# Half of an expert-coefficient build placed among the query and pick steps of the second pass

**Trace summary.** The page is one execution under the profiler, slowest core; times in us unless marked ns, Lnnn a source line. Parts: engine busy times, 40 slices in busy tenths (PEclk is TensorE's granted clock), DMA queues, the critical chain, the costliest instruction groups (busy, mean ns, idle before and its releaser), DMA issues.

```text
span 2333.9 us, 18378 instructions
## 1 busy us (share of the span) xinstructions
PE 1801.5 (77%) x5999; PEld 1243.6 (53%) x5999; DVE 1608.5 (69%) x3483; ACT 375.3 (16%) x878; POOL 905.6 (39%) x787
## 2 busy tenths in 40 slices
PE   5969809978878689310066799999996599999999
PEld 2445704456666245210066566666665566666666
DVE  0562895967676559999999755565658976666664
ACT  1231002122213110000066200000007620000000
POOL 0000014644453535553533545454441354454442
PEclk9958958957767789655578899999998799999999
DMA  4503237996775687664733899999993479999998
GB/s 152 162 0 132 103 137 238 330 304 208 231 257 175 207 307 254 197 196 136 235 109 108 310 409 409 409 409 409 409 407 130 144 275 409 409 409 409 409 409 337
DMA packets 229799, 623.81 MB, mean 267 GB/s; under 512 B 62591, under 2 KB 71059, under 8 KB 229696
## 3 DMA queue, kind: packets, MB, share of 16 engines
q0 software_dynamic: 110592, 402.70, 47.0%
q1 hardware_dynamic: 118248, 216.79, 25.4%
q10 hardware_dynamic: 864, 3.15, 0.3%
HBM read 611.75 MB, written 11.04 MB: 267 GB/s over the span
## 4 chain that ended last, share of the span: by engine, by line
PE 44%; DVE 19%; ACT 2%; DMA 1%; issue 1%; POOL 0%; ACTq 0%; SPq 0%; PEldq 0%; DVEq 0%
PE ps L1165 38%; DVE rows L1777 7%; PE ps L1151 3%; PE ps L1094 1%; DVE arena L1807 1%; DVE arena L1812 1%; PE ps L1114 1%; ACT arena L1454 1%; DVE arena L1825 1%; DVE arena L1717 1%; DVE arena L1713 1%; DVE arena L1692 1%; DVE arena L1699 1%; DVE h_rows L1807 1%; DVE arena L1693 1%
## 5 line engine op out<-in xcount | busy, mean ns | idle before, releaser
L860 POOL DMA_INDIRECT rows<-in_peer_u_dram,idx x640 | 774.9, 1211 | 1272.0 <-DVE dots L1777 830.4
L1777 DVE CUSTOM_DVE_ANT_0 rows<-rows,h_rows 128x1024 f32<-128x1024 f32 x640 | 763.9, 1224 | 265.3 <-DMA rows<-in_peer_u_dram,idx 260.8
L1165 PE MATMUL ps<-arena 128*128 128x512 f32 x2048 | 883.0, 594 | 9.6 <-DMA arena<-in_peer_v_dram 6.9
L1165 PEld LDWEIGHTS ps<-arena 128*128 128x128 f32 x2048 | 604.8, 295 | 286.1 <-issue 11.0
L1825 DVE SCALAR_TENSOR_TENSOR arena<-rows,dots,arena 128x1024 f32<-128x1024 f32 x128 | 164.4, 1285 | 86.6 <-DMA rows<-in_peer_v_dram,idx 86.1
L924 PE MATMUL ps<-arena 128*128 128x512 f32 x400 | 177.7, 603 | 1.4 <-DVE arena L1567 1.4
L860 POOL DMA_INDIRECT rows<-in_peer_v_dram,idx x128 | 126.6, 989 | 126.3 <-DVE arena L1825 107.3
L1151 PE MATMUL ps<-arena 128*128 128x128 f32 x688 | 114.7, 322 | 62.2 <-ACT arena L1454 62.2
L1114 PE MATMUL ps<-arena 128*128 128x256 f32 (+1 forms) x512 | 156.5, 464 | 2.3 <-ACT arena L1393 2.3
L1151 PEld LDWEIGHTS ps<-arena 128*128 128x128 f32 x688 | 101.8, 228 | 74.2 <-issue 74.2
L1633 DVE SCALAR_TENSOR_TENSOR arena<-arena 128x128 f32<-128x128 f32 (+1 forms) x360 | 129.4, 435 | 0.8
(11 more groups left out here) (179 smaller groups left out, 1512.5 us busy)
## 6 DMA issues: line engine op xcount, KB each, us to landing
arena<-in_peer_v_dram SPq DMA_DIRECT2D x256, 512.0 KB, 6.8
arena<-in_w_in_dram SPq DMA_DIRECT2D x10, 2048.0 KB, 9.2
arena<-in_peer_wq_dram SPq DMA_DIRECT2D x8, 2048.0 KB, 10.2
rows<-in_peer_u_dram,idx POOLq DMA_INDIRECT x640, 9.1
arena<-in_w_out_dram SPq DMA_DIRECT2D x4, 2048.0 KB, 9.3
arena<-in_cache_k_dram SPq DMA_DIRECT2D x64, 128.0 KB, 7.3
arena<-in_cache_v_dram SPq DMA_DIRECT2D x32, 256.0 KB, 4.3
arena<-in_x_prompt_dram SPq DMA_DIRECT2D x8, 512.0 KB, 9.1
```

Of the source, the lines that this page charges most:

```text
L860: nc.gpsimd.indirect_dma_start(rows[:, (row + k) % SLOTS, :], None, table[0], bass.IndirectOffsetOnAxis(ap=idx[:, n * GRP + k:n * GRP + k ...
L1165: ins = pe.matmul(bank(2 * s + half), coefs[:, s, :, i], vring[:, n % VRING, 512 * half:512 * (half + 1)], start=(i == 0), stop=False, ski ...
L1777: v.tensor_tensor_reduce(rows[:, r % SLOTS, :], rows[:, r % SLOTS, :], h_rows[:, e % 2, :], 1.0, 0.0, ALU.mult, ALU.add, dots[:, n * GRP + ...
```

**Old kernel.**

| | before |
|---|---|
| median of 3 runs | 2330.2 us (2327.92 to 2332.88) |
| the profiled execution | 2335.86 us |
| its span in the profile | 2333.9 us |
| mean granted TensorE clock | 0.855 of full speed |
| TensorE busy (PE) | 1801.5 us, 77% |
| VectorE busy (DVE) | 1608.5 us, 69% |
| ScalarE busy (ACT) | 375.3 us, 16% |
| GpSimd busy (POOL) | 905.6 us, 39% |

**Task.**

```python
qh = (xb @ peer_wq).reshape(PEER_TOKEN_BLOCK, PEER_HEADS, 2, PEER_HALF)
s = jnp.einsum('thcd,ckd->thck', qh, peer_keys)
sv, si = lax.top_k(s, PEER_TOPK)                      # 16 of 128 keys, for 8 heads x 2 halves
cand = sv[:, :, 0, :, None] + sv[:, :, 1, None, :]
top_s, pos = lax.top_k(cand.reshape(..., 256), PEER_TOPK)
eidx = ...                                            # 8 x 16 = 128 picked experts of 16384
g = jax.nn.softmax(top_s, axis=-1)
u = jnp.take(peer_u, eidx, axis=0)
act = jax.nn.gelu(jnp.einsum('thkd,td->thk', u, xb), approximate=False)
vv = jnp.take(peer_v, eidx, axis=0)
return jnp.einsum('thk,thkd->td', g * act, vv)
```

**Change tried.** The split, the turn of the picks and the 32 quads of tile e = 0 are placed among the query, pick step and pick items of the second pass, evenly over these 46 places, behind the item of each place. Its coefficient matrix lies where the caches, the keys and the values were; the buffers of the trunk are laid out in another order for that. For this tile ScalarE scales all four arrays of a quad instead of three. Its first copy waits until the second pass's results are stored. The 32 quads of e = 1 stay after the last pick step, with one dots group after each four.

```diff
-BUILD_SHARE = (8, 16)
+BUILD_SHARE = (4, 16)
...
+    begin = out.index(("fence", "out", 1))
+    assert out.index(("coef", 0)) < begin
+    places = [i for i, it in enumerate(out) if i > begin and it[0] in ("query", "pickstep", "pick")]
+    built, mixed = 0, []
+    for i, it in enumerate(out):
+        mixed.append(it)
+        if i == begin:
+            mixed += [("split", 0), ("turnpicks", 0)]
+        if i in places:
+            upto = QUADS * (places.index(i) + 1) // len(places)
+            mixed += [("quad", 0, q) for q in range(built, upto)]
+            if built < QUADS == upto:
+                mixed.append(("quadend",))
+            built = upto
+    assert built == QUADS
+    out = mixed
...
-        for e in DENSE[G]:
+        for e in DENSE[G][1 - G:]:
             for q in range(QUADS):
                 out.append(("quad", e, q))
...
-    for e in DENSE[0]:
-        out += [("split", e), ("turnpicks", e)]
+    out += [("split", 1), ("turnpicks", 1)]
     build(0)
...
+        cache_all = trunk_sb([P, 16, 512])
         kT = trunk_sb([P, CC, NT * P])
         v_sb = trunk_sb([P, NT, AW])
...
+        late_xy = [one_hots(t) for t in (dense_sb(8 * P), dense_sb(8 * P), h_rows[:, 1, :])]
...
+        early_xy = [one_hots(t) for t in (dense_sb(8 * P), dense_sb(8 * P), mflat[:, 0:8 * P])]
...
                 if it[0] == "turnpicks":
-                    nc.scalar.copy(picksT[:, it[1] % 2, :, :].rearrange("p w t -> p (w t)"),
+                    if it[1] == 0:
+                        act.wait_ge(v_out, 16 * (DEC_B + NT - 1))
+                        wait_pass_stored(act, 1)
+                    nc.scalar.copy(picks_of(it[1]).rearrange("p w t -> p (w t)"),
...
-                for t in range(BY_ACT):
-                    y = xy[m % XQ][:, 1, t, :]
-                    ins = nc.scalar.mul(y, y, picksT[:, e % 2, 2, 4 * q + t:4 * q + t + 1])
+                for t in range(BY_ACT if e else 4):
+                    y = one_hot_slot(it)[:, 1, t, :]
+                    ins = nc.scalar.mul(y, y, picks_of(e)[:, 2, 4 * q + t:4 * q + t + 1])
```

More of the change, by code:

```diff
@@ L287, in trunk_sb @@
             return part.rearrange("p (a b c) -> p a b c", a=shape[1], b=shape[2])
+        cache_all = trunk_sb([P, 16, 512])
         kT = trunk_sb([P, CC, NT * P])
         v_sb = trunk_sb([P, NT, AW])
[L291 to L298, removed]
         convS = trunk_sb([P, CC, DEC_B * (HIST + DEC_T)]).rearrange("p c (b w) -> p c b w", b=DEC_B)
         kc_more = trunk_sb([P, 2, 512])
+        convP = trunk_sb([P, CC, HIST + SEQ])
+        g2_bc = trunk_sb([P, D])
+        mixT_all = trunk_sb([P, DC * TMAX])
+        hT_all = trunk_sb([P, DC * TMAX])
+        q_or_top = trunk_sb([P, CC * TMAX])
+        wbuf = trunk_sb([P, 2, DC, 512])
+        work = trunk_sb([P, 4096])
         ident = sb("ident", [P, P])
@@ L364, in trunk, with one_hots, picks_of, one_hot_slot @@
         vring = dense_sb(VRING * D).rearrange("p (a d) -> p a d", a=VRING)
-        xy = [t.rearrange("p (w t k) -> p w t k", w=2, t=4) for t in (dense_sb(8 * P), dense_sb(8 * P), h_rows[:, 1, :])]
+        def one_hots(part):
+            return part.rearrange("p (w t k) -> p w t k", w=2, t=4)
+        late_xy = [one_hots(t) for t in (dense_sb(8 * P), dense_sb(8 * P), h_rows[:, 1, :])]
         y_last = dense_sb(D)
-        picksT = dense_sb(2 * 3 * P).rearrange("p (s w t) -> p s w t", s=2, w=3)
+        late_picks = dense_sb(2 * 3 * P).rearrange("p (s w t) -> p s w t", s=2, w=3)
+        o3 = P * NKEY
+        early_picks = dense_sb(3 * P).rearrange("p (w t) -> p w t", w=3)
+        early_xy = [one_hots(t) for t in (dense_sb(8 * P), dense_sb(8 * P), mflat[:, 0:8 * P])]
+        assert o3 <= 16 * 512 + 2 * NT * 512 + 4 * 8 * 46 + 1024 + 4 * 542 + 1024
+        def picks_of(e):
+            return late_picks[:, e % 2, :, :] if e else early_picks
+        def one_hot_slot(it):
+            return (late_xy if it[1] else early_xy)[quads.index(it) % XQ]
         xs = work[:, 0:2 * D].rearrange("p (a d) -> p a d", a=2)
@@ L379, in trunk @@
         lnr = work[:, CC * TMAX:CC * TMAX + TMAX]
-        qh = mflat[:, 0:2 * TMAX].rearrange("p (a t) -> p a t", a=2)
-        rest = mflat[:, 2 * TMAX:2 * TMAX + 3 * P].rearrange("p (a t) -> p a t", a=3)
+        qh = mflat[:, 8 * P + 7 * P:8 * P + 7 * P + 2 * TMAX].rearrange("p (a t) -> p a t", a=2)
+        rest = mflat[:, 8 * P + 7 * P + 2 * TMAX:DC * TMAX].rearrange("p (a t) -> p a t", a=3)
         x_third = kT[:, :, :].rearrange("p c t -> p (c t)")[:, 0:D]
@@ L1150, in quad @@
                 for t in range(4):
-                    ins = pe.matmul(b[:, t * P:(t + 1) * P], xy[m % XQ][:, 0, t, :], xy[m % XQ][:, 1, t, :],
+                    ins = pe.matmul(b[:, t * P:(t + 1) * P], one_hot_slot(it)[:, 0, t, :], one_hot_slot(it)[:, 1, t, :],
                                     start=(t == 0), stop=True, skip_group_check=True)
@@ L1804, in make_quad @@
                     dve.wait_ge(build_mm, built(quads[m - XQ]))
-                x, y = xy[m % XQ][:, 0, :, :], xy[m % XQ][:, 1, :, :]
-                first, second, c = (picksT[:, e % 2, w, t0:t0 + 4] for w in range(3))
+                x, y = one_hot_slot(it)[:, 0, :, :], one_hot_slot(it)[:, 1, :, :]
+                first, second, c = (picks_of(e)[:, w, t0:t0 + 4] for w in range(3))
                 v.tensor_tensor(x, second.unsqueeze(2).to_broadcast([P, 4, P]),
                                 iota_f[:, :].unsqueeze(1).to_broadcast([P, 4, P]), ALU.is_equal)
-                for t in range(BY_ACT, 4):
+                by_act = BY_ACT if e else 4
+                for t in range(by_act, 4):
                     v.tensor_scalar(y[:, t, :], iota_f[:, :], first[:, t:t + 1], c[:, t:t + 1],
                                     ALU.is_equal, ALU.mult)
-                v.tensor_tensor(y[:, 0:BY_ACT, :], first[:, 0:BY_ACT].unsqueeze(2).to_broadcast([P, BY_ACT, P]),
-                                iota_f[:, :].unsqueeze(1).to_broadcast([P, BY_ACT, P]),
+                v.tensor_tensor(y[:, 0:by_act, :], first[:, 0:by_act].unsqueeze(2).to_broadcast([P, by_act, P]),
+                                iota_f[:, :].unsqueeze(1).to_broadcast([P, by_act, P]),
                                 ALU.is_equal).then_inc(xy_made, 1)
```

**Effect.** Run time went up by 2.9%.

| | before | after |
|---|---|---|
| median | 2329.1 us (2326.5 to 2332.9, 4 runs) | 2397.4 us (2393.0 to 2400.7, 4 runs) |
| ratio, 95% interval | | 1.0291 (1.0266 to 1.0316) |
| span in the profile | 2333.9 us | 2398.4 us |
| mean granted TensorE clock | 0.855 | 0.845 |
| TensorE busy | 1801.5 us | 1831.3 us |

The change makes the kernel 68 us slower, although VectorE has 6 us less to do. To see where, the span is cut in three: from the end of the second pass's trunk to the last pick step, from there to the first streamed chunk, and the rest. The lines give the busy time by stretch, first before, then after. The columns are the length, the busy time of PE, PEld, DVE, ACT and POOL, the granted clock, the DMA share and GB/s.

A forecast was written before the change was run, and what follows sets the result against it. VectorE was taken to set the pace where the change acts. From 2330 us, 17 us saved and 38 us of new waits gave 2330 - 17 + 38 = 2351 us; predicted 2350 us, range 2316 to 2372 us.

The forecast's parts named there:

- The other way that the prediction held possible: Query stretch: dots groups cover nearly all new waits, loss under 8 us, time about 2318 us; chance of faster 0.22.
- The build stretch after the last pick step gives back 53 us: Build stretch: 32 quads less at about 1.36 us, with most idle time between, about 51 us; picks' second turn another 2.
- The moved quads cost VectorE 42 us where it is already full, and idle time absorbs 6 of them: Earlier stretch: 32 quads at about 1.3 us add 42 us on VectorE; idle time at gathers near 1100 us absorbs perhaps 6.
- The sum of these steps, 17 us saved: Build stretch and moved quads together, before the new wait: 53 - 42 + 6 = 17 us saved.
- The quad delays the next scores by a new wait: Among the queries: VectorE waits for scores behind TensorE's quad and next query, 3 to 5 us at some ten of fifteen, 38 us.
- The way from VectorE's quad to the ranking of the next scores: Per query: ScalarE 1.6, TensorE's quad 1.4, query 5.3, scores 0.8 us; 9 us or more with hand-overs, longer at lower clock.
- What VectorE has to fill the way with: During that way, VectorE has only one or two groups of four dots, 4.7 us each.
- The count: Among the second pass's queries: some ten of the fifteen lose 3 to 5 us each.

**Why the prediction was wrong in size and right in direction.**

**The measured outcome and its cause.** The kernel took 2397.4 us instead of 2329.1, 2.9% more; the prediction was 2350 us, with 2372 as its upper end. The cause is the order of the items on TensorE. A quad (the coefficients of four tokens) stands between query m and query m+1. It waits for one-hot arrays that VectorE makes only after ranking the scores of query m-1, and the scores of m, which VectorE ranks next, stand behind query m+1, which stands behind the quad. VectorE's wait for scores rose from 6.8 us in two pieces to 91.1 us in sixteen. With TensorE alone taking each quad one query later, and all else as in the changed kernel, the kernel took 2317.8 us and the wait was 11.7 us. With the quads kept out of the queries altogether it took 2309.2 us. With the placement undone and the new buffer layout kept it took 2329.2 us. The other way that the prediction held possible, dots groups covering nearly all of the waits and 2318 us, did not come about.

**The build stretch after the last pick step gives back 53 us: right.** It went from 138.4 to 86.1 us, 52.3 us less.

**The moved quads cost VectorE 42 us where it is already full, and idle time absorbs 6 of them: right.** VectorE's busy time from the end of the trunk to the last pick step rose by 38.8 us, and its idle time there, the waits for scores left out, fell by 6.6 us. The sum of these steps, 17 us saved, can be read by itself where no quad stands among the queries: 19 us saved. With the quads among the queries and TensorE taking them one query later, 10.5 us were saved.

**The quad delays the next scores by a new wait: the mechanism was right, and its size is the step that failed.** The prediction put it at 3 to 5 us at some ten of fifteen queries, 38 us in all. It measured 84.3 us. Three things were under-sized:

- The way from VectorE's quad to the ranking of the next scores was taken as 9 us. It is 11.1 us, since TensorE has stood idle for 6.8 us and then runs at its lower rate: the quad took 2.05 us where it takes 1.13 at the full clock, the query 6.98 us instead of 5.33. The prediction took the quad, 1.4 us, from the build stretch (granted clock 0.79) and the query from a row at the full clock, and mentioned the lower clock only for the later queries. The clock is the smaller part: with useless products that held it at 0.98 instead of 0.80, eight rounds of ranking shortened from 108.5 to 95.6 us, against 56.4 us before the change. Of the 52 us added, 13 go with the clock, 12 are VectorE's own work on the quads, and some 27 are waits that stay.
- What VectorE has to fill the way with was taken as one or two dots groups (four gathered rows each) of 4.7 us. Of the twelve long waits behind the first ranking, ten had one group and two had none. The longest, 9.8 us, had none: pick-step work and a quad come last on VectorE before the ranking.
- The count was taken as ten. Sixteen rankings waited: the first 10.1 us (5.0 before), twelve of the others between 4.8 and 9.8 us, 76.6 us together, and three under 2 us, 4.4 us together (one of them, 1.8 us, was there before). The three belong to places where two queries follow each other without a quad or where more dots lie between.

Twelve times 6.4 us is already twice the 38 us. Nothing in the sum allowed for such errors adding up in one direction: the waits come in series on the engine that sets the pace, so a wait of 6.4 us where 3.8 were taken counts at every round, and the range should have reached higher.

TensorE stood idle for 6.8 us ahead of the quad and did not take the query behind it, though that query needs nothing of the quad: the run that changed nothing but the order on TensorE took it first and removed 79 us of waiting. The Trainium skill, page "PSUM — Partial Sum Buffer", section "Engine vs sequencer instructions", says that TensorE's matmuls start and complete in program order and that a weight load can overlap those in flight. This trace agrees.

The mean granted clock from the first to the ninth ranking was 0.80, where it was 1.00 before the change: TensorE was at its lower level, 1.2 GHz, for part of that time. The same quad took 2.05 us after an idle gap of 6.8 us and 1.13 us in the run with TensorE one query later, after a gap of 1.0 us. The Trainium skill, page "TensorE: Matmul & The Clock Gate", section "What's actually happening", names 1.2 GHz as the rate of an idle or cold array, half of the full 2.4 GHz. The trace agrees in direction; the quad took 1.8 times as long.

**What to carry to other kernels.**

Work put into another stretch costs more than its own time when it makes two engines take turns. Before placing an item, follow the round on the engine that has slack: whose output does it wait for, and what stands behind it that the full engine wants next? Here it was enough to let TensorE take the same quad one query later, or to place the quads where no query stands behind them. And size such a wait with the durations that the waiting engine will have after its idle time, then multiply by every round.

**What the runs showed of the hardware that was not expected.**

TensorE's records behind a gap of 6.7 us are already those of the lower rate. The eight records of each of the first six quads took 2.04 to 2.05 us together, against 1.13 us at the full clock. The query behind a quad began at the lower rate and ended faster: it took between 5.8 and 7.4 us in all instead of 5.33. With 4.5 us of such a gap filled by useless products and 2.4 us left empty, nine of the twelve quads concerned in two runs took 1.13 us, and the other three 1.64 to 2.05. The length of the gap ahead of a quad alone does not tell its rate: with TensorE taking the quads one query later, three quads behind gaps of 2.8 us took 1.13, 1.31 and 2.05 us. The useless products made the kernel about 8 us faster at six quads and about 6 us at all 21, gains near the scatter of the runs; at three of the later quads they ran past the moment at which the quad was ready.
